# Score products of two attention items issued side by side at every second step

**Profile.** One profiled execution on the slowest core, in us unless ns is written; L12 is line 12 of the kernel. 1 busy time (PEld: TensorE's weight loads), 2 busy tenths in 40 slices (PEclk: granted clock), 3 DMA queues, 4 the chain that ended last, 5 costly groups with the idle time before them and its releaser, 6 DMA issues.

```text
span 3358.9 us, 52347 instructions; the slowest of 8 cores (3329.8 to 3358.9 us)
## 1 busy us (share of the span) xinstructions
PE 2829.0 (84%) x17260; PEld 1415.5 (42%) x17260; DVE 1419.6 (42%) x2952; ACT 1251.8 (37%) x2244; POOL 450.6 (13%) x915
## 2 busy tenths in 40 slices
PE   3768888888889988898979988998899988987665
PEld 1333434443444434443434344434444444434554
DVE  1253534345343634346254634363436434362334
ACT  2232224322363326533233335323633365321742
POOL 1002100210002000110011000200020001220610
PEclk8879999799989999799979997999989987998888
DMA  9648893367413361134513441345124521387985
GB/s 243 135 99 175 174 224 116 98 153 220 162 44 130 138 223 53 58 143 143 206 43 130 156 163 57 132 143 202 44 98 143 204 78 47 131 186 220 162 169 202
DMA packets 129792, 474.25 MB, mean 141 GB/s; under 512 B 50828, under 2 KB 61372, under 8 KB 87868
## 3 DMA queue, kind: packets, MB, share of 16 engines
q1 hardware_dynamic: 49536, 340.48, 29.1%
q0 software_dynamic: 64000, 93.11, 16.8%
q10 hardware_dynamic: 15996, 37.32, 3.0%
HBM read 460.06 MB, written 83.45 MB: 162 GB/s over the span
## 4 chain that ended last, share of the span: by engine, by line
PE 47%; DVE 20%; DMA 12%; ACT 9%; issue 9%; DVEq 1%; POOL 1%; ACTq 1%; SPq 0%; POOLq 0%
PE ps L404 19%; PE ps L1375 7%; PE ps L412 6%; PE ps L783 5%; DMA s_ring<-wslots 5%; DVE s_wk L1437 4%; DVE s_wk L1440 4%; PE ps L762 3%; ACT s_wk L1403 3%; DVE s_wk L1434 3%; DMA s_kbT<-cbk 2%; PE ps L1330 2%; DMA wscr<-s_ring 2%; ACT s_pT L830 2%; DVE s_U L1445 2%
## 5 line engine op out<-in xcount | busy, mean ns | idle before, releaser
L1330 PE MATMUL ps<-s_hT,s_ring 128*128 128x512 bf16 (+2 forms) x3552 | 662.8, 345 | 76.6 <-DVE s_hT L362 28.6
L404 PE MATMUL ps<-s_hT,s_ring 128*128 128x512 bf16 (+1 forms) x2816 | 580.5, 365 | 28.2 <-DMA s_ring<-wscr 11.0
L1330 PEld LDWEIGHTS ps<-s_hT,s_ring 128*128 128x128 bf16 x3552 | 332.7, 100 | 401.2 <-issue 128.0
L404 PEld LDWEIGHTS ps<-s_hT,s_ring 128*128 128x128 bf16 x2816 | 266.9, 100 | 329.1 <-issue 45.2
L1375 PE MATMUL ps<-s_ring,s_U 128*128 128x512 bf16 (+1 forms) x1496 | 343.4, 390 | 10.7 <-DMA s_ring<-wslots 9.6
L837 ACT ACTIVATE s_pT<-ps,s_biasB 128x1024 bf16<-128x1024 f32 (+1 forms) x320 | 282.7, 907 | 141.0 <-PE ps L762 135.7
L1276 DVE TENSOR_TENSOR s_wk<-ps,s_wk 128x512 f32<-128x512 f32 (+1 forms) x216 | 139.0, 646 | 416.0 <-ACT s_wk L1265 360.8
L1403 ACT ACTIVATE s_wk<-s_wk 128x512 f32<-128x512 f32 (+1 forms) x198 | 117.6, 594 | 481.2 <-DVE s_wk L1440 481.1
L1265 ACT ACTIVATE s_wk<-ps,s_bg 128x512 f32<-128x512 f32 (+1 forms) x216 | 139.8, 652 | 341.9 <-PE ps L404 341.0
L830 ACT ACTIVATE s_pT<-ps 128x1024 bf16<-128x1024 f32 (+3 forms) x256 | 183.0, 743 | 137.9 <-PE ps L762 107.5
L1375 PEld LDWEIGHTS ps<-s_ring,s_U 128*128 128x128 bf16 (+1 forms) x1496 | 148.9, 101 | 191.9 <-issue 33.5
(11 more groups left out here) (166 smaller groups left out, 3145.5 us busy)
## 6 DMA issues: line engine op xcount, KB each, us to landing
s_ring<-wscr SPq DMA_DIRECT2D x184, 1024.0 KB, 5.8
s_ring<-wscr SPq DMA_DIRECT2D x62, 1152.0 KB, 5.4
s_ring<-wslots POOLq DMA_DIRECT2D x34, 1024.0 KB, 12.7
wscr<-s_ring SPq DMA_DIRECT2D x26, 1024.0 KB, 8.2
s_xt<-xp POOLq DMA_DIRECT2D x32, 512.0 KB, 8.5
y_p<-s_xt ACTq DMA_DIRECT2D x32, 512.0 KB, 5.6
s_wk<-xp SPq DMA_DIRECT2D x28, 512.0 KB, 5.6
s_ring<-wscr SPq DMA_DIRECT2D x16, 768.0 KB, 4.8
```

What stands on the lines that cost most here:

```text
L404: m = pe.e.matmul(bk[:, 0:ncols], lhsT=wv[0:kpart, k, c0:c0 + 128], rhs=rhs(k), start=(k == 0), stop=(k == K - 1))
L1330: m = pe.e.matmul(bank(key)[:, c0:c1], lhsT=wv[:, k, (cc % 2) * 128:(cc % 2 + 1) * 128], rhs=hT[:, k, c0:c1], start=(k == 0), stop=(k == K ...
```

**Starting point.**

- time, median of 3 runs: 3387.35 us (3367.43 to 3644.28)
- span of the profiled execution, slowest core: 3358.9 us (others from 3329.8)
- TensorE busy: 2829.0 us (84%)
- VectorE, ScalarE, GpSimd busy: 1419.6, 1251.8, 450.6 us
- granted clock of TensorE, mean of the core: 0.913
- attention of step n = 7, 2710 to 2755 us: TensorE busy 41.45 us, ScalarE 31.31, clock 0.90
- the same, 2755 to 2800 us: TensorE busy 39.40 us, ScalarE 30.66, clock 1.00
- the same, 2815 to 2840 us (kind A): TensorE busy 19.49 us, ScalarE 15.03, VectorE 12.33, clock 0.50

**Computes.**

```python
# M, 4 heads of 128: 256 memory tokens
s = einsum('bqhd,bmhd->bhqm', q, mk) * 128 ** -0.5;  o = softmax(s) @ mv
# B, 4 heads with two maps of 64: all earlier chunks
s = einsum('bqhmd,bkhmd->bhmqk', q, k) * 64 ** -0.5
s = where(allowed, s - slopes * dist, NEG_INF)
p = softmax(s);  o = (p[:, :, 0] - lam * p[:, :, 1]) @ v
# A, 8 heads of 64: own chunk and the 8 before it
s = einsum('bnqhd,bnkhd->bhnqk', qc, kband) * 64 ** -0.5 + bias
o = softmax(where(valid, s, NEG_INF)) @ vband
```

**Change tried.** The two calls of `t_qk` ahead of the loop stay. In the loop, nothing is issued at even steps; at odd steps i the score products of items i+1 and i+2 are issued one after the other, where before each step issued those of item i+2. The order of everything else, and all waits, are the same.

```diff
         t_qk(n, its, 0)
         t_qk(n, its, 1)
         for i in range(len(its) + 12):
-            if i + 2 < len(its):
-                t_qk(n, its, i + 2)
+            if i % 2:
+                for j in (i + 1, i + 2):
+                    if j < len(its):
+                        t_qk(n, its, j)
             if 0 < i <= len(its):
                 t_pv(n, its, i - 1, opened)
             t_bank7(n, i)
```

**Effect.** The kernel now needs 1.6% more time.

The changed kernel takes 1.0158 times as long as the kernel before, 95% interval 1.0107 to 1.0209, some 53 us more where 30 us less were forecast. Its five times lie between 3415.48 and 3666.08 us (median 3428.0), those of the kernel before between 3367.43 and 3644.28; both sets hold disturbed executions, which the ratio leaves out. It lies outside the predicted range, on the other side.

A forecast was written before the change was run, and what follows sets the result against it. TensorE was taken to set attention's pace while late projection products fill it; 29 us gained on B items plus some 6 elsewhere, less some 5 lost, net 30 off 3387: 3356 us predicted, between 3325 and 3390.

The forecast's parts named there:

- A change between 64-row and 128-row products costs 0.10 us, twice per item; the new order removes half: In attention of the eight prompt steps, removing every second visit to 64-row products saves 0.10 us per item.
- 288 B items are bound by TensorE, 288 x 0.10 = 29 us: In attention, B items carrying late projection products are paced by TensorE and gain 0.10 us each, 29 us in all.
- A items are near a balance, gain 6 us: 224 A items and 32 B items without late products, nearer a balance of three engines, gain some 6 us together.
- 5 us lost by coupling at the ends of heads: At even steps one item fewer has scores ready; some 5 us lost where TensorE waits for VectorE.
- The way to the other side that the prediction named: ScalarE dry 0.3 us per pair, 270 pairs: 80 us lost less 35 gained, about 3430; over 2% slower: chance 0.05.

**Why the prediction was wrong.**

**The main cause.** Issuing the scores of two items side by side at every second step means that every second item's scores come one step later. TensorE works in order, so they then stand behind one more block of value products and behind whatever goes through bank 7. ScalarE has used up its ready scores by then and stands idle: its idle time between exponentials rose from 277 to 335 us per core, and attention grew by 56 us, from 824 to 880. The rest of the kernel changed by 10 us. With half of the delay, every second item's scores behind one more block of value products only, the kernel took 0.78% longer than before (0.46 to 1.11); kind B lost 10 us there with 142 of its 160 pairs kept apart. With the pairs issued one block of value products later it took 5.5% longer (4.4 to 6.7). With one pair per head undone it took only 0.52% longer (0.36 to 0.68).

**"A change between 64-row and 128-row products costs 0.10 us, twice per item; the new order removes half": held, and was not worth what it seemed.** After the change both items' products can run as one block, with the value products 0.53 us behind its beginning, where two single visits took 0.32 us each. But on one core 96 of the 272 pairs of A and B were torn apart by TensorE's wait for an exponential. TensorE's busy time in attention fell by 33 us (660.82 to 628.14), and the time went up all the same. Putting one value product between the two made attention 88 us longer still, but that number also holds a lower clock and later output banks. The Trainium skill, "TensorEngine Tiling (Array Packing)", Key Properties, says that changing the tiling mode drains TensorE. The trace agrees with it as far as the starts of rows show: two late products of 0.21 us each leave 0.10 us before the next 64-row pair starts, and a 64-row pair leaves as much before the value products. Where both are 128-row products, in kind M, the value products started 0.43 us behind a pair of scores, which is two times 0.21 with nothing between.

**"288 B items are bound by TensorE, 288 x 0.10 = 29 us": this step failed.** It took one item with two late products in the middle of a head, where TensorE's 1.31 us stood against ScalarE's 1.10, for all 288. In the trace of the kernel before, 98 of the 288 have one late product (1.10 us in the median, which the prediction itself said gains nothing) and 48 have none, so that by its own condition half of the 29 us was not there. For the rest, TensorE bounds an item only while scores lie ready for ScalarE; in the new order the two engines wait for each other in turn (TensorE's waits for exponentials ahead of score products rose from 16.8 to 76.5 us, and ScalarE's for scores of B by 30 us). Kind B lost 28 us. With the exponential cut to half, in both orders, the same change gained 2 us in kind B: with a ScalarE that has room the loss goes, but the 29 us do not come.

**"A items are near a balance, gain 6 us": this step failed too.** A head of kind A is a closed loop of latencies: normalization frees the output banks, value products, scores of the fifth item, exponential, mask, value products, normalization. Shares of busy time don't show it; the start of the value products of two heads in a row does. The fifth item's scores came 1.29 us instead of 0.53 us after the head's first value product, ScalarE's idle time grew from 1.86 to 2.62 us and the loop from 8.36 to 9.05 us. Kind A lost 24 us.

**"5 us lost by coupling at the ends of heads": mis-sized more than ten times over.** Even with nothing gained it would have had to be 53, and near 90 had the 29 and 6 us of gain stood. Putting the early scores back at the first steps of each head alone, right behind the wait for the output banks, undid 78 of 280 pairs and returned 35 of 53 us of attention. It brought the kernel to 1.0052 of the kernel before (1.0036 to 1.0068). The places where a pipeline refills after a stall carried two thirds of the loss.

**The way to the other side that the prediction named came true in its sign and near its size**: ScalarE dry once per pair for want of the next scores, about 3430 us. The stated range ended at 3390 and left it out. It did not come true in its shape, as the loss was not spread evenly over the pairs: undoing 28% of them returned two thirds. And its first half, that the second product of a pair holds TensorE in a wait, was not needed. Moving the pair behind the value products took TensorE's waits for exponentials ahead of the scores of A and B from 77.6 to 11.3 us on one core, and its attention still grew from 875 to 1009 us.

**Open.** What one change between row modes costs end to end, and the 10 us outside attention, were not settled. How the 24 us of kind A divide between delay and pairing was not tested either.

**What to carry to other kernels.**

When producer and consumer alternate on an in-order queue, moving a producer's instruction later to save a set-up costs look-ahead, and is paid where the consumer runs dry: here for two thirds at the refill after a stall, and less in the steady middle. Before pricing such a change, find the loop (the same event in two units in a row), and ask what the consumer has ready at the moment of each long wait. If a merge of two visits is wanted, leave the first visit after each stall single and early. Even so the merge gained nothing here (1.0052). More buffers for the consumer would be the other way; no run tried it.

**What the runs showed that was not expected.**

Cutting the exponentials to half, 506 to 333 us of ScalarE's busy time in attention, made the kernel faster by only 1.0% (0.9902), and attention of core 5 shorter by 31 us of 827. So ScalarE's load sets little of the time in this attention. That latency from one engine to the next sets more of it than load does is shown for the loop of kind A alone; TensorE was busy for 80% of attention, and no run gave it less work. And one value product between the two score products of a pair cost kind B 88 us beyond the changed kernel but made kind A 10 us shorter (24 us lost became 14). Some of the 88 us is the lower clock; the rest, and kind A's gain, no run here explains.
